# Expert weights in loads of one whole matrix (32768 bytes to a partition) instead of quarters (8192 bytes)

### Which function is being tuned?

```python
def grouped_moe(x, w_router, router_bias, w_gate, w_up, w_down):
    ...
    gates = jnp.sum(jax.nn.one_hot(idx, N_EXPERTS, dtype=jnp.float32) * w[..., None], axis=1)
    y = jnp.zeros((B * S, D), jnp.float32)
    for e in range(N_EXPERTS):
        h = jax.nn.silu(xt @ w_gate[e]) * (xt @ w_up[e])
        y = y + gates[:, e:e + 1] * (h @ w_down[e])
```

### What does the change do?

A load now brings a whole matrix: each partition gets eight consecutive rows of it, 32768 contiguous bytes, in place of two rows in each of four loads. The ring has 20 slots, five matrices; the twentieth comes from a smaller scratch for software DMA. A load waits until all four slots are used, and TensorE waits once per matrix. Only the last matrix of the last layer is loaded in four parts, each with its own semaphore. Since partition p holds rows 8p to 8p+7, the transposed inputs must have features in that order: the gather, gate and up streams read columns in groups of four (four columns, then four left out for the other half), and the transposes read every fourth column. The pooling matrices take two slots of a matrix's four.

```diff
--- before.py
+++ after.py
@@ -52,7 +52,8 @@
 NONE = 1000.0
 
 
-RING, UNIT = 19, 2048
+RING, UNIT = 20, 2048
+PAIR = 4
 W_IN_UNITS, W_OUT_UNITS = 12, 4
 MIX_UNITS = W_IN_UNITS + W_OUT_UNITS
 EXPERT_UNITS = 12
@@ -67,7 +68,7 @@
 
 POOL_SLOT = tuple((TURN_UNITS + i) % RING for i in range(2))
 POOL_UNITS = len(POOL_SLOT)
-FIRST_SLOT = (0, (TURN_UNITS + POOL_UNITS) % RING)
+FIRST_SLOT = (0, (TURN_UNITS + PAIR) % RING)
 
 C_GQ, C_GK, C_GV, C_GG, C_LR = 0, 256, 512, 1024, 1536
 C_DQ, C_DK, C_DV = 1568, 2080, 2592
@@ -88,7 +89,7 @@
 
 def turn_loads(layer, slot):
 
-    return sum(moe_slot(layer, j) == slot for j in range(TURN_UNITS))
+    return sum(moe_slot(layer, j) == slot for j in range(0, TURN_UNITS, PAIR))
 
 
 def pool_landed(i, turns0):
@@ -97,8 +98,17 @@
     return turns0 * (16 * turn_loads(0, slot)) + 16 * (MIX_SLOT.count(slot) + 1)
 
 
+def alone(layer, j):
+
+    return layer == DEPTH - 1 and j > TURN_UNITS - PAIR
+
+
 def moe_landed(layer, j, turns0, layer_turn):
 
+    if alone(layer, j):
+        slot = moe_slot(layer, j)
+        return layer_turn * 16 + 16 * (MIX_SLOT.count(slot) + POOL_SLOT.count(slot) + 1)
+    j -= j % PAIR
     slot = moe_slot(layer, j)
     value = layer_turn * (16 * turn_loads(layer, slot)) + 16 * (MIX_SLOT.count(slot) + j // RING + 1)
     if layer:
@@ -432,23 +442,29 @@
                 sp.wait_ge(unit_used, u - 7)
                 sp.dma_start(ring[:, MIX_SLOT[u], :], A["w_out_units"][n]).then_inc(landed[MIX_SLOT[u]], 16)
 
-            weights = [[A[w][layer].rearrange("e (u p k) n -> (e u) p (k n)", k=2, p=P)
+            weights = [[A[w][layer].rearrange("e (p k) n -> e p k n", p=P)
                         for w in ("w_gate", "w_up", "w_down")] for layer in range(DEPTH)]
 
             def load_turn(layer, turn, last_turn, first=None):
 
 
-                for j in range(TURN_UNITS):
-                    e, part = divmod(j, EXPERT_UNITS)
-                    m, q = divmod(part, 4)
+                for j in range(0, TURN_UNITS, PAIR):
+                    e, m = divmod(j // PAIR, 3)
                     slot = moe_slot(layer, j)
                     if j >= RING:
-                        sp.wait_ge(unit_used, turn * TURN_UNITS + moe_used(layer, j - RING))
+                        sp.wait_ge(unit_used, turn * TURN_UNITS + moe_used(layer, j + PAIR - 1 - RING))
                     elif first:
                         first(slot)
                     else:
-                        sp.wait_ge(unit_used, last_turn * TURN_UNITS + moe_used(layer, last_of_slot(layer, slot)))
-                    sp.dma_start(ring[:, slot, :], weights[layer][m][4 * e + q]).then_inc(landed[slot], 16)
+                        sp.wait_ge(unit_used, last_turn * TURN_UNITS + moe_used(layer, last_of_slot(layer, slot + PAIR - 1)))
+                    src = weights[layer][m][e]
+                    dst = ring[:, slot:slot + PAIR, :].rearrange("p s (k n) -> p (s k) n", k=2)
+                    if alone(layer, j + PAIR - 1):
+                        for i in range(PAIR):
+                            rows = slice(2 * i, 2 * i + 2)
+                            sp.dma_start(dst[:, rows, :], src[:, rows, :]).then_inc(landed[slot + i], 16)
+                    else:
+                        sp.dma_start(dst, src).then_inc(landed[slot], 16)
 
             def after_mixer(slot):
                 if slot in MIX_SLOT:
@@ -465,11 +481,11 @@
                     sp.wait_ge(s_psum, DIFF_HEADS)
                 elif slot == SLOT_BIAS:
                     sp.wait_ge(s_ready, NT * DIFF_HEADS)
-                else:
+                elif slot != RING - 1:
                     sp.wait_ge(gla_o_psum, NT)
 
 
-            load_turn(0, 0, None, after_mixer)
+            load_turn(0, 0, None, lambda slot: [after_mixer(slot + i) for i in range(PAIR)])
             more0 = more_rounds_of(sp, 0)
             with sp.Fori(0, ROUNDS - 1) as r:
                 with sp.If(more0 > r):
@@ -488,7 +504,7 @@
             for slot, (dst, src) in zip(POOL_SLOT, pool_units):
                 sp.wait_ge(unit_used, more0 * TURN_UNITS + moe_used(0, last_of_slot(0, slot)))
                 sp.dma_start(dst, src).then_inc(landed[slot], 16)
-            load_turn(1, turns0, None, after_layer_0)
+            load_turn(1, turns0, None, lambda slot: after_layer_0(POOL_SLOT[1] if POOL_SLOT[0] == slot else slot + PAIR - 1))
             more1 = more_rounds_of(sp, 1)
             with sp.Fori(0, ROUNDS - 1) as r:
                 with sp.If(more1 > r):
@@ -813,34 +829,42 @@
             project_out(3)
 
 
-            def of_pair_rows(src, j):
-
-                return src[:, 2 * P * (j // 2):2 * P * (j // 2 + 1)].rearrange("p (n k) -> p k n", k=2)[:, j % 2, :]
+            def every_fourth(src, j):
+
+                return src.rearrange("p (n k) -> p k n", k=4)[:, j, :]
+
+            def fours(src, h):
+
+                return src.rearrange("p (n h k) -> p h n k", h=2, k=4)[:, h, :, :]
 
             def gather(m):
                 pe.wait_ge(pick_ready, m + 1)
                 for t in range(NT):
                     for h in range(2):
                         last = mm(bank[7][SLOTS * h:SLOTS * (h + 1), :], pick[:, t, :],
-                                  x_sb[:, t, HALF * h:HALF * (h + 1)], start=t == 0, stop=t == NT - 1)
+                                  fours(x_sb[:, t, :], h), start=t == 0, stop=t == NT - 1)
                 last.then_inc(gather_psum, 1)
 
             def transpose_gathered(m):
                 pe.wait_ge(xg_ready, m + 1)
                 for j in range(4):
-                    last = transpose(bank[7][:, P * j:P * (j + 1)], of_pair_rows(xg, j))
+                    last = transpose(bank[7][:, P * j:P * (j + 1)], every_fourth(xg, j))
                 last.then_inc(xgT_psum, 1)
 
-            def stream(dst, lhs, layer, unit0, turns0, layer_turn):
+            def stream(dst, lhs, layer, unit0, turns0, layer_turn, columns=True):
 
                 for q in range(4):
                     slot = moe_slot(layer, unit0 + q)
-                    pe.wait_ge(landed[slot], moe_landed(layer, unit0 + q, turns0, layer_turn))
+                    if q % PAIR == 0:
+                        pe.wait_ge(landed[slot], moe_landed(layer, unit0 + q, turns0, layer_turn))
+                    elif alone(layer, unit0 + q):
+                        pe.wait_ge(landed[slot], moe_landed(layer, unit0 + q, turns0, layer_turn))
                     for kk in range(2):
                         k = 2 * q + kk
+                        weight = ring[:, slot, D * kk:D * (kk + 1)]
                         for h in range(2):
                             last = mm(dst[SLOTS * h:SLOTS * (h + 1), :], lhs[:, k % 4, SLOTS * (k // 4):SLOTS * (k // 4 + 1)],
-                                      ring[:, slot, D * kk + HALF * h:D * kk + HALF * (h + 1)],
+                                      fours(weight, h) if columns else weight[:, HALF * h:HALF * (h + 1)],
                                       start=k == 0, stop=k == KD - 1)
                     last.then_inc(unit_used, 1)
 
@@ -857,7 +881,7 @@
                 pe.wait_ge(h_ready, n + 2)
                 pe.wait_ge(y_ready, n + 1)
                 for i in range(4):
-                    last = transpose(bank[6][:, P * i:P * (i + 1)], of_pair_rows(hidden, i))
+                    last = transpose(bank[6][:, P * i:P * (i + 1)], every_fourth(hidden, i))
                 last.then_inc(hT_psum, 1)
                 transpose_gathered(m + 1)
                 pe.wait_ge(scat_ready, n + 1)
@@ -865,7 +889,7 @@
                     last = transpose(bank[5][:, P * t:P * (t + 1)], scat[:, t, :])
                 last.then_inc(scatT_psum, 1)
                 pe.wait_ge(hT_ready, n + 1)
-                stream(bank[6], hT, layer, unit0 + 8, turns0, layer_turn)
+                stream(bank[6], hT, layer, unit0 + 8, turns0, layer_turn, columns=False)
                 pe.wait_ge(y_ready, n + 2)
                 pe.wait_ge(scatT_ready, n + 2)
                 for t in range(NT):
@@ -1531,7 +1555,7 @@
     import concourse.bacc as bacc
     from concourse.bass_utils import run_bass_kernel_spmd
 
-    nc = bacc.Bacc("TRN2", target_bir_lowering=False, num_devices=1)
+    nc = bacc.Bacc("TRN2", target_bir_lowering=False, num_devices=1, dynamic_dma_scratch_size=4096)
     arrays = {name: np.ascontiguousarray(inputs[name]) for name in NAMES}
     arrays.update(laid_out(inputs))
     arrays.update(constants())
```

### Where does the old version spend its time?

How to read it: one execution, slowest core, us unless ns; L and a number is a source line. 1 busy time by engine, 2 the same in 40 slices (tenths; PEclk the granted TensorE clock), 3 DMA queues, 4 the chain that set the end, 5 groups by cost and what they waited for, 6 DMA issues and landing times.

```text
span 1125.3 us, 12636 instructions
## 1 busy us (share of the span) xinstructions
PE 1025.7 (91%) x5102; PEld 445.3 (40%) x5102; DVE 259.0 (23%) x566; ACT 149.3 (13%) x271; POOL 10.4 (1%) x24
## 2 busy tenths in 40 slices
PE   6999869999999999999999659999999999998995
PEld 5998653333333333333333433333333333332231
DVE  4656752111111111111101551111111111111114
ACT  6545420000000000000001121000000000000001
POOL 1000000000000000000000000000000000000000
PEclk9999877999999999999999879999999999999998
DMA  9736594999999999999999989999999999999994
GB/s 360 286 119 256 213 366 187 423 421 421 421 421 422 420 422 421 420 421 420 423 420 415 418 362 418 421 421 421 420 422 421 420 422 420 421 421 421 421 420 173
DMA packets 62556, 432.22 MB, mean 384 GB/s; under 512 B 6967, under 2 KB 8263, under 8 KB 11292
## 3 DMA queue, kind: packets, MB, share of 16 engines
q1 hardware_dynamic: 60780, 425.41, 91.8%
q0 software_dynamic: 1712, 5.92, 1.3%
HBM read 430.24 MB, written 1.06 MB: 383 GB/s over the span
## 4 chain that ended last, share of the span: by engine, by line
PE 75%; DMA 15%; DVE 7%; issue 1%; ACT 1%; SPq 1%; DVEq 0%
PE bank L842 50%; DMA ring<-w_up_dram 14%; PE bank L824 5%; PE bank L548 5%; PE bank L874 4%; PE bank L566 3%; PE bank L567 2%; PE bank L568 2%; DVE xT L1501 2%; DVE small L1381 1%; DVE x_sb L1387 1%; DVE x_sb L1395 1%; PE bank L932 1%; SPq L451 1%; DMA ring<-x_T_dram 0%
## 5 line engine op out<-in xcount | busy, mean ns | idle before, releaser
L842 PE MATMUL bank<-ring,arena 128*64 128x512 f32 x2048 | 454.6, 598 | 12.6 <-DMA ring<-w_up_dram 10.7
L842 PEld LDWEIGHTS bank<-ring,arena 128*64 128x64 f32 x2048 | 143.3, 137 | 319.0 <-issue 291.1
L842 PE MATMUL bank<-ring,xT 128*64 128x512 f32 x1024 | 226.8, 595 | 0.0
L1495 DVE TENSOR_TENSOR xT<-xT,bank 128x512 f32<-128x512 f32 x32 | 22.0, 688 | 498.1 <-PE bank L842 498.1
L842 PEld LDWEIGHTS bank<-ring,xT 128*64 128x64 f32 x1024 | 70.7, 137 | 133.2 <-issue 126.0
L874 PE MATMUL bank<-xT,arena 64*128 64x512 f32 x256 | 63.6, 615 | 28.7 <-DVE xT L1501 28.7
L1144 ACT ACTIVATE xT<-bank 128x512 f32<-128x512 f32 x32 | 19.1, 597 | 494.0 <-PE bank L842 493.9
L961 ACT ACTIVATE arena<-bank 128x512 f32<-128x512 f32 (+3 forms) x71 | 34.0, 480 | 327.7 <-PE bank L824 285.6
L1501 DVE COPY xT<-bank 128x512 f32<-128x512 f32 x32 | 22.1, 692 | 213.0 <-PE bank L842 213.0
L824 PE MATMUL bank<-x_sb,arena 128*64 128x512 f32 x272 | 67.7, 620 | 0.0
L874 PEld LDWEIGHTS bank<-xT,arena 64*128 64x128 f32 x256 | 22.0, 186 | 72.0 <-DVE xT L1501 56.9
(11 more groups left out here) (191 smaller groups left out, 599.2 us busy)
## 6 DMA issues: line engine op xcount, KB each, us to landing
ring<-w_gate_dram SPq DMA_DIRECT2D x128, 1024.0 KB, 26.0
ring<-w_up_dram SPq DMA_DIRECT2D x128, 1024.0 KB, 26.0
ring<-w_down_dram SPq DMA_DIRECT2D x128, 1024.0 KB, 26.0
ring<-w_in_units_dram SPq DMA_DIRECT2D x12, 1024.0 KB, 13.7
ring<-w_out_units_dram SPq DMA_DIRECT2D x4, 1024.0 KB, 4.7
ln_par<-ln_g_dram POOLq DMA_DIRECT2D x4, 512.0 KB, 6.6
ln_par<-ln_b_dram POOLq DMA_DIRECT2D x4, 512.0 KB, 7.5
ring<-x_T_dram SPq DMA_DIRECT2D x2, 512.0 KB, 4.6
```

What stands on the lines that cost most here:

```text
L842: last = mm(dst[SLOTS * h:SLOTS * (h + 1), :], lhs[:, k % 4, SLOTS * (k // 4):SLOTS * (k // 4 + 1)], ring[:, slot, D * kk + HALF * h:D * k ...
L1495: v.tensor_tensor(hidden, silu_g, bank[5][:, :], ALU.mult).then_inc(h_ready, 1)
```

### How fast was the old version?

| | us |
|---|---|
| median of 3 runs | 1128.42 (1127.11 to 1128.9) |
| the profiled execution | 1127.72, its span 1125.3 |
| TensorE busy | 1025.7 (91%) |
| expert streams, one wait: gate and up (L842) | 454.6 |
| expert stream: down (L842) | 226.8 |
| hardware DMA queue, share of 16 engines | 91.8% |
| mean traffic over the span | 383 GB/s of reads |

### Did it help?

Run time stayed within half a per cent, down by 0.43%.

The changed kernel took 1123.35 us (median of 8 runs, 1118.54 to 1127.84), the kernel before beside it 1127.9 us (1127.1 to 1130.05). The ratio is 0.9957, 95% interval 0.9937 to 0.9976: faster, by 4.6 us. The profiled execution took 1123.07 us.

A forecast was written before the change was run, and what follows sets the result against it. The weight stream was taken to set the pace late in each layer, so DMA idle time and rate decide. Idle terms of +3.4, +8.3 and +5.1 (+16.8) against -21 for rate gave 1124 us, range 1112 to 1145.

The forecast's parts named there:

- added idle time: DMA engines idle at three places because of coarse loads, with the twentieth slot deducted: +16.8 us in sum.
- a faster stream: Weight transfers: 0.06 us less per unit, about 431 GB/s, on some 344 units not hidden by a full ring: -21 us.
- coarse waits: Queue and TensorE wait for a matrix (7.04 us of TensorE work) instead of a quarter (1.8), at three places.
- The weight stream paces each layer's end: From 521 us in layer 0 and 1012 in layer 1: transfers 29.9 us per expert, TensorE 27.2.
- the slot's credit: Twentieth unit of the ring: 2.5 us deducted from the layer 0 cost and again from the cost between the layers.
- 5.9 in layer 0: Experts' start with a full ring: queue resumes after one matrix (188.3 us), not one unit (182.4); +3.4 after deducting 2.5.
- 5.5 + 5.3 between the layers: After layer 0's last matrix lands: 5.5 later through pooling, 5.3 for the first matrix freed; +8.3 after deducting 2.5.
- 5.1 in the tail: Last up matrix: 7.0 us of stream remain after landing where 1.9 did: +5.1; last down matrix stays in quarters.
- the small packets: DMA stream: 1284 beside 80 loads in 200 us, 16 per load; their vanishing was part of the expected rate gain.
- The rival forecast: Rate bound by bytes alone stays at 421 GB/s, granularity paid in full: 1145 us; slower was given 0.35.
- Groups of four columns: Streams reading four columns at a time keep the old pace, being contiguous in 16 bytes.
- Waits of 3 us for whole matrices: TensorE's waits of 3 us in place of 0.5 were expected not to pull the clock down.

### Why was the prediction right, and what each step measured?

The forecast was 1124 us, from 16.8 us of added idle time against 21 us from a faster stream; the measured time was 1123.35. The main cause of the measured gain is the twentieth slot, not the size of the loads. The kernel before with only that slot added took 1123.65 us against 1128.59, ratio 0.9949, the same as the whole change (0.9957). The larger loads gained and lost alike: kept with quarter loads and quarter waits, the changed kernel took 1121.75 us; waiting for whole matrices, still by quarter loads, 1144.16 us; with whole-matrix loads in runs of 32768 bytes, 1123.35 us. So the coarse waits cost 22.4 us and the longer packets gave back 20.8.

- **The weight stream paces each layer's end.** It was forecast that TensorE needs 27.2 us per expert and the transfers 29.9, so that idle time of the DMA engines and their rate decide. Both traces bear it out: TensorE's period stayed 27.17 us, and its idle time before the last up matrices (about 0.5 us before a quarter in the kernel before, 1.79 us before the last whole matrix in the changed kernel) is put down to DMA. The forecast gave 521 and 1012 us as the start of this phase. These are the times at which loads were issued that TensorE waited for later; in layer 0 it first waited at 543.73 us. No term of the sum used them.
- **The coarse waits cost 21.8 us before the slot's credit** (5.9 in layer 0, 5.5 + 5.3 between the layers, 5.1 in the tail). Measured, with quarter loads in both kernels: 22.4 us in all. In their traces the parts are 3.7 us in layer 0, 12.5 between the layers and 5.1 in the tail. Only the tail came out as forecast; the first two missed by about 2 us each, one way and the other, so the close total is partly luck. In layer 0 the queue did go on 5.2 us later (185.34 in place of 180.16 us); why the last up matrix landed only 3.7 us later stays open. Between the layers, part of the excess is the clock: with whole-matrix waits the first matrix of layer 1 was used up 9.5 us after its start (676.50 to 685.99 us, at a granted clock of 0.50 until 680 us and 0.87 until 685), not 7.1 as at full clock.
- **The slot was put at 2.5 us per layer, 5.0 in all.** Alone it measured 1128.59 - 1123.65 = 4.9 us. The ring fills while TensorE routes tokens and the DMA engines then stand still; one more MB there is 2.49 us of stream less in each layer. In the sum it hid as a deduction from two costs, and I did not see that it alone was the size of the net gain. When I came to expect its effect on its own, I counted it once instead of twice: the kernel with the slot and the new order ran 1121.75 us where I had said 1125 to 1129. Counted twice, the slot still leaves about 1.3 us of that; the traces show an earlier rise of the clock at the start of the experts beside it, which was not tested.
- **The rate was estimated at 431 GB/s, worth 21 us.** Measured: 431 GB/s, 20.8 us. No row showed such a cost, so the size was a guess that held. The forecast named the small packets, 16 with each load, and the starts of data packets together. It is the data packets: one load per matrix in runs of 8192 bytes had a quarter of the small packets and stayed at 421 GB/s, 1144.11 us. The half of the reason that named the small packets was wrong, although the number held. The rival forecast, a stream that stays at 421 GB/s, was put at 1145 us, and both kernels with whole-matrix waits at that rate took 1144. Each data packet costs 9 to 10 ns in each engine: in runs of 4096 bytes the stream fell to 409 GB/s and the kernel took 1165.59 us.
- **Groups of four columns cost nothing.** The new order alone gave a ratio of 0.9999 (0.9989 to 1.0008), and at full clock the 64 gate and up matmuls of an expert take 13.88 us with it and without. The Trainium skill, "SBUF — State Buffer", section "Door 1: The DMA port swizzle (why `[64,N]` ≈ `[32,N]`)", says that consecutive accesses to the same 16-byte line keep full bandwidth. By that rule the groups, each 16 bytes, should stream at the old pace, and the trace agrees.
- **Waits of 3 us for whole matrices should not pull the clock down.** In the trace of the changed kernel those waits were at most 1.87 us, each matrix behind one took 7.09 us, and the clock held; waits of 3 us never came. At 421 GB/s the waits reached 2.9 us and the clock did not always hold. These are stretches of the trace with one load per matrix in runs of 8192 bytes (first the stretch and its length; then busy us of PE, PEld, DVE, ACT, POOL; granted clock, busy share of the DMA engines, GB/s):

```profile
1105.00:1110.00 5.00, 5.00 (x26) 1.57 (x22) 0.00 (x0) 0.00 (x0) 0.00 (x0) 1.00 1.01 423
1110.00:1115.00 5.00, 2.55 (x8) 0.77 (x8) 0.00 (x0) 0.60 (x1) 0.00 (x0) 0.74 1.01 421
1115.00:1120.00 5.00, 5.00 (x24) 1.60 (x22) 0.00 (x0) 0.00 (x0) 0.00 (x0) 0.92 0.91 378
```

and two matrices of the same trace (start us, us, engine, line, operation):

```profile
1082.92 7.09 PE L866 MATMUL bank<-ring,arena 128*64 128x512 f32 x32 [2.41 <-DMA ring<-w_up_dram]
...
1112.75 8.59 PE L866 MATMUL bank<-ring,arena 128*64 128x512 f32 x32 [2.45 <-DMA ring<-w_up_dram]
```

After an idle time of 2.45 us the granted clock was 0.74 over five microseconds and 32 matmuls took 8.59 us; after 2.41 us, one expert earlier, they took 7.09. So these waits can pull the clock down, and their length alone does not say when. Here it struck the last up matrix, where it adds 1.5 us. Where more experts follow, the next wait came out shorter instead (0.54 us after a matrix of 8.78, with four loads and one wait), since the stream sets the pace. Beside the 2.4 us between the layers told above, how much of the 22.4 us is the clock's was not measured apart.

### What carries over to other kernels?

When a stream from memory sets the pace, count three things separately: the time per byte with its price per packet, how much the ring takes in while the consumer is away, and how much finished data waits for the last piece of a load. A close total does not vouch for its parts. Longer packets and coarser waits tend to come together, and here each was worth about 21 us against the other. Before a bundled change is credited, run its cheapest part alone. Here one more slot, 4.9 us, was as large as the whole gain.

### What did the runs show of the hardware?

- A DMA packet costs each engine about 9 ns beside its bytes: runs of 4096, 8192 and 32768 bytes gave 409, 421 and 431 GB/s, which is 9.1 ns a packet for the first step and 9.7 for the second. The order in memory does not do it: runs of 8192 bytes that lie 32768 bytes apart streamed at 421 GB/s too. The Trainium skill, "DMA: Bandwidth & Descriptors", section "Why small descriptors are slow (HBM only)", names a fixed overhead of about 3 cycles per packet as one of two costs. Taken at the 850 MHz of its section "Where 436 GB/s comes from", that would be, as an estimate from the page, 3.5 ns. The direction agrees, the measured price is over twice that, and the measurement decides.
- Without its two packets (2 x 9.3 ns, taken off 2.433 us) a MB would take an estimated 2.414 us, 434 GB/s. The Trainium skill, "DMA: Bandwidth & Descriptors", section "Where 436 GB/s comes from", gives 435 GB/s as the fabric's ceiling, which is near it.
- The 16 small packets that go with each load cost nothing that could be seen: with a quarter of them, at the same run length of 8192 bytes, the rate stayed at 421 GB/s and the time was 1144.11 us against 1144.16.
- The clock at which the experts begin differs from kernel to kernel. The first 64 gate and up matmuls of layer 0 took 16.81 us in the kernel before, 15.31 in the changed kernel and 13.95 with quarter waits and twenty slots; at full clock they take 13.9.
- The changed kernel's runs spread over 9 us, with the mean granted clock in step: 1118.54 us at 0.977, 1123.07 at 0.972, 1127.84 at 0.964. The kernel with quarter waits and twenty slots stayed within 0.6 us. That a wait for a whole matrix exposes the stream to the moment at which the clock rises, and TensorE to idle times that lower it, would explain the spread; it was not tested.
